# Token-tile-wise turn from the output projection into the FFN, and other places for the early projection units

### What does this kernel compute?

```python
mod = (jax.nn.silu(c) @ w_mod[i] + b_mod[i])[:, None, :]
mod_c = jax.nn.silu(c_ctx) @ w_mod[i] + b_mod[i]
...
h = modulate(rms_norm(x, mix_norm_pre[i]), sh1, sc1)
hc = modulate(rms_norm(ctx, mix_norm_pre[i]), sh1c, sc1c)
p = h @ w_in[i]
...
mix = jnp.concatenate([delta_output(...), conformer_branch(...)], axis=-1)
x = x + g1 * rms_norm(mix @ w_out[i], mix_norm_post[i])
hf = modulate(rms_norm(x, ffn_norm_pre[i]), sh2, sc2)
x = x + g2 * rms_norm(swiglu(hf, w_gate[i], w_up[i], w_down[i]), ffn_norm_post[i])
```

### What does the change do?

The eight output units of the last column block (c = 3) are taken by token tile: all eight for tile 0, then all eight for tile 1. Four of them are split into buffers of their own (`xw_hi`, `xw_lo_a`, `xw_lo_b`). The steps behind them are made per token tile, in an order written out as `INTO_FFN`, on one list with the products of tile 1 and with the first four FFN units, which are taken by tile too (`ft`). The four early projection units of a quarter stand behind its steps 2, 3, 5, 6 in place of 2, 3, 4, 5. The core of the diff:

```diff
-TURNED = (6, 7, 2, 3, 4, 5, 6, 7, 1)
+TURNED = (6, 6, 2, 2, 4, 4, 6, 6, 0)
+SPREAD = (2, 3, 5, 6)
+BY_TILE = 4
...
-        if at >= 2 and early:
+        if at in SPREAD and early:
...
-        unit(("wo", c, kg), QS)
+        u = ("wo", c, kg)
+        if c == 3:
+            plan.extend([("hi", (u,)), ("lo", (u,))] + [("mm", (u, half * NT)) for half in range(2)])
+            if kg == 5:
+                plan.extend([(k, (t, 2)) for t in range(NT) for k in ("ysq", "yg")])
+            continue
+        unit(u, QS)
         if n < 2:
             plan.extend([(k, (0, q)) for q in (2 * n, 2 * n + 1) for k in ("gb", "gbc")])
         if (c, kg) == (2, 5):
             plan.extend([(k, (t, i)) for i in (0, 1) for t in range(NT) for k in ("ysq", "yg")])
-        if (c, kg) == (3, 5):
-            plan.extend([(k, (t, 2)) for t in range(NT) for k in ("ysq", "yg")])
-    plan.extend([(k, (i,)) for i in range(3) for k in ("fh", "fl")])
-    plan.extend([("ysq", (t, 3)) for t in range(NT)] + [("ysm", ()), ("yrt", ()), ("fh", (3,))])
-    plan.extend([("yg", (t, 3)) for t in range(NT)] + [("yrc", ())])
-    plan.extend([(k, (t, c)) for c in (3, 0, 1, 2) for t in range(NT) for k in ("pn", "psq")])
-    plan.extend([("xT", (FFN, kp)) for kp in range(6)])
-    plan.extend([("psm", ()), ("xrt", (FFN,)), ("xrc", (FFN,)), ("xdg", ())])
-    plan.extend([("xT", (FFN, 8)), ("xTc", (FFN, 8)), ("fx", (FFN, 0)), ("fm", (FFN, 0)), ("fhi", (FFN, 0)), ("fx", (FFN, 1)),
-                 ("xT", (FFN, 6)), ("xT", (FFN, 7))])
-    for kp in range(8):
-        plan.append(("flo", (FFN, kp)))
-        plan.extend([("fm", (FFN, kp + 1)), ("fhi", (FFN, kp + 1))] if kp < 7 else [])
-        plan.extend([("fx", (FFN, kp + 2))] if kp < 6 else [])
-        if kp == 1:
-            plan.append(("fl", (3,)))
-        elif kp in SPLIT_AT:
-            plan.extend([("fh", (SPLIT_AT.index(kp) + 4,)), ("fl", (SPLIT_AT.index(kp) + 4,))])
+    plan.extend(into_ffn())
     plan = splits_ahead(plan)
     ring = [u for kind, key in plan if kind in ("hi", "mrm")
             for u in ([key[0]] if kind == "hi" else [("mr", *key, 0), ("mr", *key, 1)])]
     return plan, ring
+
+
+INTO_FFN = """
+    ysm 0, ysq 0 3, yrt 0, yg 0 3, yrc 0, mm 0 1, mm 0 3, mm 1 1, xT 0 0, mm 1 3, mm 2 1, mm 2 3, mm 3 1, mm 3 3,
+    mm 4 1, mm 4 3, mm 5 1, mm 5 3, mm 6 1, mm 6 3, mm 7 1, mm 7 3, xT 3 0, xT 1 0, xT 8 0, fh 0, pn 0 0, pn 0 3,
+    fh 1, psq 0 3, psq 0 0, pn 0 2, pn 0 1, psq 0 1, fh 2, psq 0 2, ysq 1 3, psm 0, xrt 0, fl 0, yg 1 3, ysm 1,
+    yrt 1, xT 2 0, xT 4 0, xT 5 0, xT 6 0, xrc 0, xdg 0, yrc 1, xTc 8 0, pn 1 3, fx 0 0, pn 1 0, fx 1 0, pn 1 2,
+    flo 0 0, fl 1, fm 0 0, fhi 0 0, fm 1 0, psq 1 0, fhi 1 0, psq 1 3, fh 3, xT 7 0, xT 0 1, ft 0 0, fx 2 0, flo 1 0,
+    pn 1 1, fx 3 0, fl 2, fl 3, flo 2 0, fm 2 0, psq 1 1, fhi 2 0, fm 3 0, psq 1 2, fhi 3 0, ft 1 0, xT 1 1, psm 1,
+    xrt 1, xrc 1, xdg 1, xT 3 1, xT 4 1, xT 8 1, ft 2 0, xT 2 1, xT 5 1, xTc 8 1, fx 0 1, fx 1 1, flo 3 0, fm 0 1,
+    fhi 0 1, flo 0 1, xT 6 1, ft 0 1, fx 2 1, fm 1 1, fhi 1 1, flo 1 1, ft 3 0, ft 1 1, xT 7 1, fx 3 1, fm 2 1,
+    fhi 2 1, fx 4 0, fx 5 0, flo 2 1, ft 2 1, fm 3 1, fh 4, fm 4 0, fhi 3 1, fx 4 1, fl 4, fm 4 1, fhi 4 0, flo 3 1,
+    flo 4 0, fhi 4 1, fx 6 0, fx 5 1, flo 4 1, fl 5, fh 5, fm 5 0, fhi 5 0, fm 5 1, fhi 5 1, flo 5 1, fx 6 1,
+    flo 5 0, fm 6 0, fhi 6 0, fx 7 0, flo 6 0, fm 6 1, fhi 6 1, flo 6 1, fx 7 1, fh 6, fl 6, fm 7 1, fm 7 0, flo 7 0,
+    fhi 7 1, flo 7 1, fhi 7 0, ft 3 1
+"""
+
+
+def into_ffn():
+    plan = []
+    for step in INTO_FFN.replace("\n", " ").split(","):
+        kind, *key = step.split()
+        key = tuple(int(n) for n in key)
+        if kind == "mm":
+            key = (("wo", 3, key[0]), key[1])
+        elif kind in ("xT", "xTc", "xrt", "xrc", "fx", "fm", "fhi", "flo"):
+            key = (FFN,) + key
+        plan.append((kind, key))
+    return plan
...
+            if u[:2] == ("wo", 3):
+                split_before[u] = UNITS[n - 2 * RING] if u[2] < BY_TILE else None
...
+            if u[:2] == ("wo", 3) and u[2] >= BY_TILE:
+                i = u[2] - BY_TILE
+                return xw_hi[:, i, 0:n], (xw_lo_a, xw_lo_b)[i // 2][:, i % 2, 0:n]
...
-                    need(act, "mm", ("wo", c, 3), QS - 1)
-                    n = COUNT[kind, key] - 1
+                    need(act, "mm", ("wo", c, 7 if c == 3 and t else 3), NT + t)
+                    n = SQUARED.index((kind, key))
...
-                    dve.tensor_tensor(hf2[:, kp % 2, :, :], PS[:, TURNED[kp], :].rearrange("p (k t) -> p k t", k=2),
-                                      bc(rsb[:, :], 1, 2), ALU.mult).then_inc(done, 1)
+                        need(dve, "flo", FFN, kp - 2, t)
+                    tok = slice(P * t, P * (t + 1))
+                    src = PS[:, TURNED[kp] + t, T * (kp % 2):T * (kp % 2 + 1)].rearrange("p (k t) -> p k t", k=2)
+                    dve.tensor_tensor(hf2[:, kp % 2, :, tok], src, bc(rsb[:, tok], 1, 2), ALU.mult).then_inc(done, 1)
...
+                        if kp == 8:
+                            need(pe, "xdg", t)
+                            need(pe, "pn", t, 0)
+                            pe.matmul(PS[:, b, 0:P], ones[:, :], dg[:, t, :], start=True, stop=True).then_inc(done, 1)
+                            continue
+                        need(pe, "pn", t, kp // 2)
+                        if kp < 2:
+                            need(pe, "pn", t, 3)
+                        if kp >= 6:
+                            need(pe, "fx", FFN, 0, t)
+                            need(pe, "fx", FFN, 1, t)
+                        for k in range(2):
+                            ins = pe.transpose(PS[:, b, T * (kp % 2) + P * k:T * (kp % 2) + P * (k + 1)],
+                                               x1[:, t, P * (2 * kp + k):P * (2 * kp + k + 1)], ident[:, :])
+                        ins.then_inc(done, 1)
+                        continue
...
+                elif kind == "ft":
+
+                    i, t = key
+                    slot, tok = (B0 + i) % RING, slice(P * t, P * (t + 1))
+                    pe.wait_ge(S["hi"], B0 + i + 1)
+                    pe.wait_ge(S["lo"], B0 + i + 1)
+                    need(pe, "flo", FFN, i, t)
+                    need(pe, "xTc", FFN, 8, t)
+                    for k in range(2):
+                        col, kt = slice(512 * k, 512 * (k + 1)), 2 * i + k
+                        ins = product(PS[:, t, :], (h_hi[:, kt, tok], h_lo[:, kt, tok]), (w_hi[:, slot, col], w_lo[:, slot, col]),
+                                      512, kt == 0, False)
+                    if t == NT - 1:
+                        ins.then_inc(f_mm, 1)
...
+                        if i < BY_TILE:
+                            continue
                         if i < 8:
-                            need(pe, "flo", FFN, i)
-                            need(pe, "xTc", FFN, 8)
+                            for t in range(NT):
+                                need(pe, "flo", FFN, i, t)
...
```

More of the change, by code:

```diff
@@ L453, in layer @@
     at_ring = {u: n for n, u in enumerate(RINGED)}
+    SQUARED = [step for step in PLAN if step[0] in ("ysq", "psq")]
     UNITS = [u for u in RINGED if u[0] != "mr"]
@@ L563, in layer @@
             slat = mb("slat", [4, P])
+        with ExitStack() as pre:
+            skip = alloc(pre)
+            skip("mix_hi_lo", [2 * KT, T])
+            xw_lo_b = skip("xw_lo_b", [2, UN], F32R)
         act_hi = sb("act_hi", [FT, T], F32R)
@@ L570, in layer @@
             rsb = alloc(pre)("rsb", [T])
+            xw_hi = alloc(pre)("xw_hi", [4, UN], F32R)
+            xw_lo_a = alloc(pre)("xw_lo_a", [2, UN], F32R)
         act_lo = sb("act_lo", [FT, T], F32R)
@@ L580, in sem @@
             return es.enter_context(nc.semaphore(name))
-        S = {kind: sem(f"s_{kind}") for kind in TOTALS if kind not in ("fh", "fl")}
+        S = {kind: sem(f"s_{kind}") for kind in TOTALS if kind not in ("fh", "fl", "ft")}
         S["fh"], S["fl"] = S["hi"], S["lo"]
@@ L952, in _ @@
                         need(act, "mm", *last_mm(split_before[u]))
+                    if u == ("wo", 3, BY_TILE):
+                        need(act, "mix_lo", NP - 1)
                     sz = unit_size(u)
@@ L967, in _ @@
                 elif kind == "xTc":
+                    need(act, "xT", *key)
+                    if key[0] == FFN:
+                        t = key[2]
+                        copy(rsb[:, P * t:P * (t + 1)], PS[:, TURNED[8] + t, 0:P], kind)
+                        continue
                     s, kp = key
[L970 to L973, removed]
                     copy(xs[s][:, :, T * kp:T * (kp + 1)],
@@ L976, in _ @@
                 elif kind == "xrt":
-                    s, = key
-                    need(act, *(("psm",) if s == FFN else ("xsq", s, 1)))
+                    s, col = key[0], slice(2 * key[0], 2 * key[0] + 2)
+                    if s == FFN:
+                        need(act, "psm", key[1])
```

(83 more changed lines are left out.)

### Where does the old version spend its time?

How to read it: one execution, slowest core, us unless ns; L and a number is a source line. 1 busy time by engine, 2 the same in 40 slices (tenths; PEclk the granted TensorE clock), 3 DMA queues, 4 the chain that set the end, 5 groups by cost and what they waited for, 6 DMA issues and landing times.

```text
span 1637.3 us, 25093 instructions
## 1 busy us (share of the span) xinstructions
PE 1545.0 (94%) x9295; PEld 1298.1 (79%) x9295; DVE 1046.0 (64%) x1446; ACT 768.8 (47%) x1044; POOL 227.5 (14%) x236
## 2 busy tenths in 40 slices
PE   4887999998989999999998999999999999999998
PEld 0557888887878898898876888888888888888886
DVE  1436798999996857675565645544544455777554
ACT  5526633443345645457355644444344444443342
POOL 2000232333332333244200000000000000000000
PEclk9998999999999999999999999999999999999999
DMA  9993555655554555564464666666666665999654
GB/s 355 395 382 97 172 182 184 197 177 196 168 177 158 168 187 196 170 208 130 142 220 127 184 190 192 187 186 190 192 192 186 188 190 176 336 324 322 229 183 139
DMA packets 190977, 334.58 MB, mean 204 GB/s; under 512 B 14706, under 2 KB 80354, under 8 KB 189985
## 3 DMA queue, kind: packets, MB, share of 16 engines
q1 hardware_dynamic: 190194, 330.89, 62.8%
q0 software_dynamic: 688, 2.39, 0.5%
HBM read 331.15 MB, written 2.10 MB: 204 GB/s over the span
## 4 chain that ended last, share of the span: by engine, by line
PE 78%; DVE 11%; DMA 4%; ACT 3%; issue 2%; SPq 2%; DVEq 0%; ACTq 0%
PE PS L1778 64%; DMA first<-in_w_mod_dram 3%; DVE cacc L1639 3%; DVE w_lo L1358 3%; PE PS L1784 2%; PE PS L2086 2%; PE PS L2040 2%; PE PS L1992 2%; SPq L711 2%; DVE sil L1467 1%; PE PS L1938 1%; DVE gh L1525 1%; PE PS L1982 1%; PE PS L1873 1%; DVE xyi L1530 1%
## 5 line engine op out<-in xcount | busy, mean ns | idle before, releaser
L924 ACT ACTIVATE w_hi<-raw 128x1024 fp32r<-128x1024 f32 (+1 forms) x426 | 448.1, 1056 | 513.4 <-PE PS L1778 430.4
L1325 DVE TENSOR_TENSOR w_lo<-raw,w_hi 128x1024 fp32r<-128x1024 f32 x264 | 322.9, 1225 | 316.6 <-ACT w_hi L924 316.5
L1778 PE MATMUL PS<-w_hi,h_hi 128*128 128x512 f32 x704 | 275.0, 391 | 1.9 <-DVE h_lo L1380 1.2
L1778 PE MATMUL PS<-w_hi,h_lo 128*128 128x512 f32 x704 | 274.0, 389 | 0.0
L1778 PE MATMUL PS<-w_lo,h_hi 128*128 128x512 f32 x704 | 273.9, 389 | 0.0
L1358 DVE TENSOR_TENSOR w_lo<-raw,w_hi 128x1024 fp32r<-128x1024 f32 (+1 forms) x162 | 201.4, 1252 | 70.5 <-ACT w_hi L924 70.5
L1778 PE MATMUL PS<-h_hi,w_hi 128*128 128x256 f32 (+1 forms) x784 | 237.6, 303 | 0.0
L1778 PE MATMUL PS<-h_hi,w_lo 128*128 128x256 f32 (+1 forms) x784 | 222.0, 283 | 0.0
L1778 PE MATMUL PS<-h_lo,w_hi 128*128 128x256 f32 (+1 forms) x784 | 221.9, 283 | 0.0
L1778 PEld LDWEIGHTS PS<-h_hi,w_hi 128*128 128x128 f32 (+1 forms) x784 | 148.9, 190 | 36.0 <-issue 27.6
L1778 PEld LDWEIGHTS PS<-w_hi,h_hi 128*128 128x128 f32 x704 | 132.1, 188 | 29.5 <-DVE h_lo L1380 1.4
(11 more groups left out here) (322 smaller groups left out, 2353.7 us busy)
## 6 DMA issues: line engine op xcount, KB each, us to landing
raw<-in_w_in_dram SPq DMA_DIRECT2D x128, 512.0 KB, 3.9
raw<-in_w_mod_dram SPq DMA_DIRECT2D x96, 512.0 KB, 5.0
raw<-in_w_gate_dram SPq DMA_DIRECT2D x88, 512.0 KB, 3.7
raw<-in_w_up_dram SPq DMA_DIRECT2D x88, 512.0 KB, 3.7
raw<-in_w_down_dram SPq DMA_DIRECT2D x88, 512.0 KB, 4.5
first<-in_w_mod_dram SPq DMA_DIRECT2D x64, 512.0 KB, 9.6
raw<-in_w_out_dram SPq DMA_DIRECT2D x32, 512.0 KB, 4.3
gin<-in_w_mod_dram SPq DMA_DIRECT2D x32, 512.0 KB, 6.0
```

Source lines behind the costliest of these rows:

```text
L924: act.activation(out_ap, in_ap, ACT.Copy).then_inc(S[kind], 1)
L1325: dve.tensor_tensor(w_lo[:, slot, :], raw[:, (R0 + n) % RING, :], w_hi[:, slot, :].bitcast(F32), ALU.subtract).then_inc(S["lo"], 1)
L1778: ins = pe.matmul(out_ap, a[i], b[j], start=start and n == 0, stop=stop and n == 2, skip_group_check=grouped)
```

### How long did it take before?

| what | value |
|---|---|
| median of three runs | 1641.25 us |
| profiled execution, its own time | 1639.05 us |
| its span in the profile | 1637.3 us |
| TensorE (PE) busy | 1545.0 us (94%) |
| VectorE (DVE) busy | 1046.0 us (64%) |
| ScalarE (ACT) busy | 768.8 us (47%) |
| HBM read / written | 331.15 / 2.10 MB |
| PE's share of the chain that ended last | 78% |
| one FFN or output product, 128x512 | 389 to 392 ns |
| one split, ScalarE / VectorE | 1056 / 1225 to 1252 ns |

### What was expected?

At the turn into the FFN TensorE was taken to bound the kernel, apart from standing still in between. The terms summed as 1641.25 - 4.2 + 0.3 - 0.8 = 1636.5, forecast 1636.3 us, range 1631.5 to 1640 us.

### What happened to the run time?

About level: a run takes 0.19% less time than it did.

| | before | after |
|---|---|---|
| median | 1639.53 us (16 runs) | 1635.14 us (16 runs) |
| ratio | | 0.9981, 95% interval 0.9973 to 0.9989 |
| profiled execution, its own time | 1639.05 us | 1638.33 us |
| its span | 1637.3 us | 1636.6 us |
| mean granted TensorE clock in it | 0.986 | 0.988 |

The kernel is faster by about 3.1 us (0.0019 of 1639.53; 1.8 to 4.4 us by the interval). The two profiled executions lie only 0.7 us apart, and the one of after is among the slowest of its kernel (1633.26 to 1639.71): one pair of traces doesn't show where 3.1 us went.

The account below looks back on a forecast made before the run.

Parts of the forecast that it names:

- the turn from the output projection into the FFN: Between last output product and first FFN product: taking output units by token tile gains 4 to 4.5 us of TensorE idle.
- the places of the early units: In the modulation, where TensorE waits 31.0 us for weights by DMA: moved early units gain 0.5 to 1 us.
- 8.0 us of idle TensorE at the turn: Waits for VectorE and ScalarE within the 14.7 us between output projection and FFN; 3.5 to 4 expected left.
- The first FFN product was to come about 6 us behind the last output product: At the turn: tile 0's second square root stands on ScalarE behind tile 1's last square, delaying the FFN about 6 us.
- Tile 1's own spreading: At the turn, after the first FFN product: tile 1's spreading costs about 2 us more of idle TensorE.
- The stall from splits at double pace: In the eight output units taken by half: wanted every 1.36 us, split takes 1.23; stall up to 1 us, 0.3 counted.
- the 10 us of the way to the slower side: Narrower steps and double-pace splits starve TensorE some 10 us, about 1645 us; slower by over 0.3% had chance 0.06.

### Why the time came out as forecast, and the parts did not

The medians went from 1639.53 to 1635.14 us; the ratio is 0.9981 (0.9973 to 0.9989), a gain of 3.1 us. Forecast were 1636.3 us, in a range of 1631.5 to 1640, from a kernel before of 1641.25, with 0.52 on a gain of over 0.3% and 0.42 on less than that. The time fell into the range, the gain of 0.19% into the less likely class. That the time was met is luck: the kernel before took 1.7 us less over sixteen runs than over the three that the forecast started from, and the two large terms were wrong in opposite directions. Of the 4.7 us of its sum 3.9 were to come from the turn from the output projection into the FFN, and the traces show that worth 0.1 us at most; 0.8 us were to come from the places of the early units, and they carry most of the gain. (The sum gives 1636.55 us; the last 0.25 down to 1636.3 has no term.)

**Main cause of the gain: the early units of the input projection stand further apart among the modulation steps.** With them behind steps 2, 3, 5, 6 of a quarter in place of 2, 3, 4, 5, and nothing else changed, the kernel took 0.9978 (0.9966 to 0.9990) of before; with the new turn alone it took 0.9989 (0.9980 to 0.9998). These two intervals overlap, and it is the traces that decide between the parts. With four units behind steps 2 to 5, TensorE comes late to the modulation steps in between, their load buffers come free late, and the load queue stands: 16.5 to 18.2 us of waiting for TensorE from 50 to 122 us in four profiles, and 369 to 393 GB/s from 60 to 80 us. With the new places the queue waits 11.4 to 15.0 us and loads 392 to 402 GB/s (four profiles); with places wider still 7.7 us and 401 GB/s. Some of that comes back as waits for ScalarE (3.9 to 4.0 us before, 5.8 to 6.4 with the new places). TensorE waits for the modulation's weights in 14 of the 32 steps (31.0 us in the first profile), so what isn't loaded in the hole is missing later: the last modulation step begins 1.4 us earlier on average and the first transposes of the keys 1.8 us earlier (162.7 us over four profiles against 164.5 over four). Worked out from the rates, 377 and 399 GB/s on average, the hole is 0.44 MB, an estimated 1.1 us of loading. The rest up to the keys may be the clock, which was low there for 14 to 17 us with the old places and for 10 us with the new; how much each brings isn't separated.

**The step that failed most: of 8.0 us of idle TensorE at the turn 3.5 to 4 were to be left.** In the trace 7.5 us are left of 8.9 (counted from 858 to 925 us, with a wait for a weight split of 0.7 and 0.6 us that the 8.0 leave out):
- The first FFN product was to come about 6 us behind the last output product, because tile 0's square root stands behind tile 1's last square. The distance held: 5.95 us (883.42 to 889.37). But waits of 1.52 and 1.35 us are in it, 2.9 us, where the sum left 1.5 to 2 for them; and the root is only half the reason, as in VectorE's order too two steps of tile 1 stand ahead of tile 0's row scales. Tile 1's own spreading, put at 2 us, cost 1.81 for its row scales and another 0.91 for the low part of its activations. That alone is 5.6 us in place of 3.5 to 4.
- A wait of 1.27 us wasn't in the sum. Two transposes of tile 0 stand in TensorE's order among tile 1's output products, before VectorE has made what they read. With them put behind the last product the stretch from the first output product to the FFN's first transposes took 181.2 us in place of 182.9, in both kernels in which this was tried.
- The products themselves weren't in it either. In that stretch 1.35 us less idle time and 1.54 us less for transposes stand against 2.86 us more at the products: 1.3 us since the clock falls to 1.2 GHz under the first six FFN products (0.43 us apart in place of 0.23), about 1.0 us in small gaps at the starts of later FFN units, the rest at restarts (0.32 us from the first to the second product behind a wait in place of 0.23).

The stretch is 182.95 and 183.07 us in two profiles of the kernel before, 183.04 and 183.06 in the two with only the places changed, and 182.91 to 182.93 in three with the new turn.

**The places of the early units** were put at 0.5 to 1 us, with the argument that the bytes stay the same. They do; that the loads had a hole was not looked for. One pair of profiles couldn't show it either: TensorE's wait for the modulation's weights is 31.0 us both before and after, but these two profiles also reach the keys at the same time (162.89 and 162.91 us). Over four profiles each that wait is 31.0 to 33.8 us (32.5 on average) with the old places and 30.6 to 32.3 (31.1) with the new.

**The stall from splits at double pace**, put at 0.3 us, didn't come: no wait for a split stands in the output projection, and four splits took 4.63 us. The narrow steps cost ScalarE 4.7 us more and starved nothing for the 10 us of the way to the slower side.

**What stays open.** Timed, the turn alone gave 0.9989 (0.9980 to 0.9998), 0.3 to 3.3 us, where the traces show 0.1; and the places gave 3.6 us (1.6 to 5.6) where the traces show 1.8 up to the keys. From the keys to the output projection all kernels do the same steps, and nine profiles take 603.5 to 612.5 us there, in step with 3 to 20 us at the lower clock, about 0.5 us for each us. Over many executions the clock isn't the same for all kernels: the mean granted clock is 0.9864 over 67 executions of before and 0.9897 over 25 of the changed kernel, with a standard deviation of 0.0015 and 0.0017 within the two, and it is 0.9879 to 0.9902 in the five other kernels. Chance between executions doesn't make that difference. Two parts of it can be placed: at the turn the lower clock lasts 3 us in place of 7 (0.001 of the mean, at no gain in time), and ahead of the keys 10 us in place of 14 to 17 (0.001 to 0.002). Whether the rest, and time with it, comes from the change isn't shown.

### What carries over to other kernels?

Where a stage waits for its loads, read the load queue's own waits beside the consumer's: a queue that stands because a buffer comes free late loses time even when every byte is needed either way. Spacing the other work between the steps that free the buffers mended most of it here; spacing it wider still cut the queue's waits further (7.7 us) and gained no more time. When an order is written out for an engine that takes its steps in order, a step that isn't ready holds up all the ready ones behind it: by the traces the two early transposes cost 1.7 us here, and without them the turn is worth that much (181.2 us in place of 182.9), too little for the timed comparison to show. And where two profiles of one kernel differ by more than the change, compare the same spots of the program over several executions, and set the time at the lower clock beside each stretch.

### What did the runs show of the hardware?

- Executions of the same kernel differ by the stretches at the lower TensorE clock. Two profiles of the changed kernel have spans of 1636.6 and 1631.8 us at mean clocks of 0.988 and 0.990, and agree to 0.01 us in the stretch of the turn. Over all 145 executions, a mean clock that is higher by 0.001 goes, within one kernel, with 0.95 us less (0.80 to 1.09, least squares with one level for each kernel). Between the keys and the output projection nine profiles of kernels with the same steps there take 603.5 us with 3 us at the lower clock and 611.8 to 612.5 us with 20. The Trainium skill, "TensorE: Matmul & The Clock Gate", section "What's actually happening", says that the gate goes by how busy the engine has been of late and isn't tied to the start of the kernel. These traces agree: from 240 to 260 us the granted clock was 0.83 in one execution of the changed kernel and 1.00 in another, and at the turn of the kernel before it fell while TensorE stood for 5.59 us (0.77 over 880 to 890 us).
- Less time at the lower clock needn't help: over 870 to 905 us the granted clock was 0.90 before and 0.95 with the new turn, but before it was low under waits and transposes, after under products, and the stretch is as long (182.95 and 182.92 us).
